# A gated linear recurrence on one core: 128x128 head squares replaced by 64x64 ones in two layouts, and two tiles' inverses in flight

## Chip, core and metric

One core of a Trainium2 chip runs the whole program, in one launch. The metric is device time in microseconds (us) of one execution. A measurement of this kernel can tell a difference of about 0.3% (9 us) from no change.

## What is computed

Two transformer blocks follow each other over 1024 tokens of width 1024. The second one mixes a dilated attention with an RWKV-7 recurrence; the change is in the recurrence alone. For each of 8 heads of 64 channels a 64x64 state is carried over the tokens:

```python
def step(state, inp):
    r_t, w_t, k_t, v_t, kk_t, b_t = inp
    sa = jnp.einsum('bhij,bhj->bhi', state, kk_t)
    state = (state * w_t[:, :, None, :] - sa[..., None] * b_t[:, :, None, :]
             + v_t[..., None] * k_t[:, :, None, :])
    y = jnp.einsum('bhij,bhj->bhi', state, r_t)
    return state, y
```

The outputs y are then normalised per head, scaled, joined by a bonus term and multiplied by a gate.

## The kernel before

The recurrence is computed in chunks of 64 tokens, two chunks to a tile of 128, eight tiles t = 0 to 7. It is one stage of the program; the engines pass a fence before it and one behind it. All its matrices are f32, and the profile shows two instructions of TensorE for one f32 matmul (80 matmuls of line 1838 in a tile are 160 instructions) and one for a transpose.

- **Preparation** (`p_prep` on TensorE, `a_prep`, `v_prep`, `g_prep` on ScalarE, VectorE and GpSimd). For tile t it turns three operands (line 1821), multiplies channels into per-head squares of 128x128 (`products`, line 1828: l, x, ab, ak), and inverts a unit triangular matrix per head in five levels: `four` (line 1838) makes the products m and n of each level, `turn` (line 1847) transposes. The two chunks of a tile lie on the diagonal of each square; masks put zero elsewhere. Between the steps ScalarE copies out of PSUM (line 1904), VectorE subtracts (line 1954), GpSimd masks the next level (line 1966). At the end come p and qs (lines 1877, 1884).
- **Chain** (`p_chain`, `v_chain`). For each chunk: u (line 1990) from the state, an addition on VectorE (2040), the state update s (2001, 2002), two operations on VectorE (2048, 2050). After both chunks the output y (2010, 2011, 2014), copied by ScalarE (2026).
- **Norm** (`v_norm`, `g_norm`, `p_norm`). Head norm of y, the gate (2062), a transposition (433) into the next stage's input.

The order of the work is written out by hand: each of these is a generator, and each engine runs `in_turn`, a piece of each at a time:

```python
for t in range(10):
    in_turn(p_prep(e, w, t) if t < 8 else iter(()), p_norm(e, w, t - 2) if t > 1 else iter(()),
            p_chain(e, w, t - 1) if 1 <= t <= 8 else iter(()))
```

So a level of tile t stands on TensorE's queue beside a piece of the chain of tile t-1, but no level of another tile does. Preparation takes PSUM banks 0 to 3 in a ring (`ab2`), chain and norm banks 4 to 7 (`cb2`); `p_bank` waits until the bank's last reader is done.

Of the kernel before, what the change touches and what calls it, by code (L numbers as in the profile page):

```python
# [10 lines left out]
ACT = mybir.ActivationFunctionType  # L11
# [93 lines left out]
def constants():  # L105
# [15 lines left out]
    lv = []  # L121
    for l in range(6):
        m = 1 << l
        t, s_ = q[:, None], q[None, :]
        lv.append(((t // (2 * m) == s_ // (2 * m)) & ((t // m) % 2 == 1) & ((s_ // m) % 2 == 0)))
    c["lvl"] = np.concatenate([x.astype(f) for x in lv], 1)
    c["slow"] = (same & (q[:, None] > q[None, :])).astype(f)
    c["supt"] = (same & (q[None, :] > q[:, None])).astype(f)
    c["incl"] = (same & (q[None, :] >= q[:, None])).astype(f)
# [89 lines left out]
def program(nc, a, out):  # L219
    ctx = ExitStack()  # L220
    with ctx, nc.allow_non_contiguous_dma(reason="small vectors onto partitions"):
# [46 lines left out]
        lvl = take(768)  # L268
        slow, supt, incl, bones = (take(128) for _ in range(4))
# [1070 lines left out]
        def y_third(e, w):  # L1340
# [7 lines left out]
            for dst, name in ((lvl, "lvl"), (slow, "slow"), (supt, "supt"), (incl, "incl"), (bones, "bones"), (hsel, "hsel")):  # L1348
                e.dma_start(dst, a["c_" + name]).then_inc(*cols_in.mark("cols"))
# [416 lines left out]

        GW, GB = MASK[:, 0:512], MASK[:, 512:1024]
        VT = AF[:, 0:4096].rearrange("p (t d) -> p t d", t=8)
        spare = [AF[:, 4096 + 1024 * j:5120 + 1024 * j] for j in range(12)]
        Tt, T_, XP, Ll, L_ = spare[0:5]  # L1770
        AB = [spare[5], spare[6]]
        AK = [spare[7], spare[8]]
        NB = [spare[9][:, 0:512], spare[9][:, 512:1024]]
        KH = [spare[10][:, 0:512], spare[10][:, 512:1024]]
        PT = [spare[11][:, 0:512], spare[11][:, 512:1024]]
        QS = [T2[:, 0:512], T2[:, 512:1024]]
        KTk, Xv = T3[:, 0:512], T3[:, 512:1024]
        SH = [T4[:, 256 * j:256 + 256 * j] for j in range(4)]
        YB, Y2 = T1[:, 0:512], T1[:, 512:1024]
# [7 lines left out]
        def pj(buf):  # L1787
            return buf.rearrange("p (q j s) -> p q j s", q=2, j=4)

        def b3(b):  # L1790
            return Bk[b].rearrange("p (j s) -> p j s", j=4)

        def mask3(m):
            return m.unsqueeze(1).to_broadcast([128, 4, 128])
# [4 lines left out]
        def pairs(buf):  # L1799
            return buf.rearrange("p (j q d) -> p q j d", j=4, q=2)  # L1800
# [14 lines left out]
        def p_prep(e, w, t):  # L1815
            z, ts_ = t % 2, tok(t)
            w.wait_ge(*ident_in.at("ident"))
            for name, src in (("tkap", KAP), ("tbet", BET), ("tkht", KHT)):
                b = p_bank(w, ab2, (name, t))
                for p in range(4):  # L1820
                    d = e.transpose(Bk[b][:, 128 * p:128 * p + 128], src[:, p, ts_], ident)
                d.then_inc(*pe.mark((name, t)))

            def products(name, l3, r3):
                for q in range(2):
                    b = p_bank(w, ab2, (name, t, q))
                    for j in range(4):
                        d = e.matmul(Bk[b][:, 128 * j:128 * j + 128], l3[64 * q:64 * q + 64, j, ts_], r3[64 * q:64 * q + 64, j, ts_],  # L1828
                                     start=True, stop=True)
                    d.then_inc(*pe.mark((name, t, q)))  # L1830

            def four(name, ready, l4, r4):
                for q in range(2):
                    b = p_bank(w, ab2, (*name, q))
                    for s_, key in ready[q]:
                        w.wait_ge(*s_.at(key))
                    for j in range(4):
                        d = e.matmul(Bk[b][:, 128 * j:128 * j + 128], pj(l4)[:, q, j, :], pj(r4)[:, q, j, :], start=True, stop=True)  # L1838
                    d.then_inc(*pe.mark((*name, q)))

            def turn(name, ready, src):
                for q in range(2):
                    b = p_bank(w, ab2, (*name, q))
                    s_, key = ready[q]
                    w.wait_ge(*s_.at(key))
                    for j in range(4):
                        d = e.transpose(Bk[b][:, 128 * j:128 * j + 128], pj(src)[:, q, j, :], ident)
                    d.then_inc(*pe.mark((*name, q)))
            products("l", KAP, BET)
            products("x", KHT, KAP)  # L1850
            b = p_bank(w, ab2, ("xv", t))
            w.wait_ge(*ve.at(("x", t, 1)))
            w.wait_ge(*vt_in[t // 2].at("v"))
            for h in range(8):
                c = (h % 2) * 512 + (h // 2) * 128
                d = e.matmul(Bk[b][:, 64 * h:64 * h + 64], XP[:, c:c + 128], VT[:, t, 64 * h:64 * h + 64], start=True, stop=True)
            d.then_inc(*pe.mark(("xv", t)))
            products("ab", BET, RHO)
            products("ak", KHT, RHO)
            turn(("tt", t, 0), [(ve, ("t", t))] * 2, T_)  # L1860
            yield
            for l in range(1, 6):
                after = ac if l == 1 else ve
                done = ("tt", t, 0) if l == 1 else ("n", t, l - 1)
                four(("m", t, l), [[(po, ("level", t, l, q)), (after, (*done, q))] for q in range(2)], Ll, Tt)
                yield
                four(("n", t, l), [[(ac, ("m", t, l, q)), (ve, ("t", t)) if l == 1 else (ac, ("tt", t, l - 1, q))] for q in range(2)], T_, XP)
                yield
                if l < 5:
                    turn(("tt", t, l), [(ve, ("n", t, l, q)) for q in range(2)], Tt)  # L1870
                yield
            b = p_bank(w, ab2, ("p", t))
            w.wait_ge(*ac.at(("tkht", t)))
            w.wait_ge(*ve.at(("n", t, 5, 1)))
            for h in range(8):
                q, j = h % 2, h // 2
                d = e.matmul(Bk[b][64 * q:64 * q + 64, 128 * j:128 * j + 128], KTk[:, 64 * h:64 * h + 64], pj(Tt)[:, q, j, :],
                             start=True, stop=True)
            d.then_inc(*pe.mark(("p", t)))
            b = p_bank(w, ab2, ("qs", t))  # L1880
            w.wait_ge(*ac.at(("xv", t)))
            for h in range(8):
                q, j = h % 2, h // 2
                d = e.matmul(Bk[b][:, 64 * h:64 * h + 64], pj(Tt)[:, q, j, :], Xv[:, 64 * h:64 * h + 64], start=True, stop=True)
            d.then_inc(*pe.mark(("qs", t)))

        def a_prep(e, w, t):
            z = t % 2
            if t > 1:
                w.wait_ge(*pe.at(("y", t - 2, 1)))  # L1890
            for name, dst, sc in (("tkap", KTk, 1.0), ("tbet", NB[z], -1.0), ("tkht", KH[z], 1.0)):
                w.wait_ge(*pe.at((name, t)))
                if name == "tkap" and t:
                    w.wait_ge(*pe.at(("p", t - 1)))
                e.activation(dst, Bk[psum.of[(name, t)]], ACT.Copy, scale=sc).then_inc(*ac.mark((name, t)))
            w.wait_ge(*pe.at(("xv", t)))
            if t:
                w.wait_ge(*pe.at(("qs", t - 1)))
            e.activation(Xv, Bk[psum.of[("xv", t)]], ACT.Copy).then_inc(*ac.mark(("xv", t)))

            def four(name, dst):
                for q in range(2):
                    w.wait_ge(*pe.at((*name, q)))
                    e.activation(pj(dst)[:, q], b3(psum.of[(*name, q)]), ACT.Copy).then_inc(*ac.mark((*name, q)))
            four(("tt", t, 0), Tt)
            yield
            for l in range(1, 6):
                if l == 1:
                    w.wait_ge(*pe.at(("xv", t)))
                else:  # L1910
                    w.wait_ge(*pe.at(("n", t, l - 1, 1)))
                four(("m", t, l), XP)
                yield
                yield
                if l < 5:
                    four(("tt", t, l), T_)
                yield
            w.wait_ge(*pe.at(("p", t)))
            e.activation(PT[z], Bk[psum.of[("p", t)]], ACT.Copy).then_inc(*ac.mark(("p", t)))
            w.wait_ge(*pe.at(("qs", t)))  # L1920
            e.activation(QS[z], Bk[psum.of[("qs", t)]], ACT.Copy).then_inc(*ac.mark(("qs", t)))

        def v_prep(e, w, t):
            z = t % 2

            def products(name, dst, mask, negative=False):
# [8 lines left out]
            if t:  # L1935
                w.wait_ge(*po.at(("level", t - 1, 5, 1)))
# [643 lines left out]
```

## Time and profile before

| | |
|---|---|
| median of three runs | 2983.63 us (2975.57 to 2985.05) |
| the profiled execution | 2981.61 us, span 2979.8 us |
| TensorE busy, whole span | 2750.6 us (92%) |
| VectorE, ScalarE, GpSimd busy | 1175.1, 863.4, 458.1 us |
| recurrence, first to last matmul | 1687.6 to 2154.6 us of the span |

Times are counted from the start of the span. PE is TensorE's matmuls and PEld its weight loads, DVE is VectorE, ACT ScalarE, POOL GpSimd. PEclk is the share of TensorE's clock that was granted: 1.00 is 2.4 GHz and 0.50 is 1.2 GHz, the only two levels here; a value between is a mean over a stretch with both. A matmul's duration is longer than the distance to the next one, since they are pipelined; so costs are read from starts.

### The profile page before, as it was taken

To read this page: it belongs to the slowest core of one execution; us is meant where nothing else is said; L and a number is where in the kernel's file an instruction comes from. 1 tells how busy PE (TensorE), PEld (TensorE's weight loads), DVE (VectorE), ACT (ScalarE), POOL (GpSimd) and SP (SyncE) were. 2 spreads that over 40 slices of the span, in tenths; PEclk is the share of its full clock that TensorE was granted. 3 is DMA by queue.
4 is the path that set the end of the run, shared out by engine and by line. 5 is a ranking of instruction groups with operands and counts; after the bars stand their busy time and mean duration, and the time that the engine had idled before them with its cause. 6 is when DMAs were issued, how large, how long until landed. Compare 5 with 4: busy or idle time off the path is not lost.

```text
span 2979.8 us, 34388 instructions
## 1 busy us (share of the span) xinstructions
PE 2750.6 (92%) x14464; PEld 2187.9 (73%) x14464; DVE 1175.1 (39%) x2039; ACT 863.4 (29%) x1586; POOL 458.1 (15%) x386
## 2 busy tenths in 40 slices
PE   7988899999999899899878799999799999999997
PEld 6756855576666678777666588888687888888886
DVE  5257223211111261154366534334345443443345
ACT  4245323211111142255333233222244122112112
POOL 1200110010110001000124324334212001001002
PEclk9989998999999999899988899989799999999998
DMA  4200400122110332000411100000042111111112
GB/s 137 104 5 1 166 0 1 36 85 71 57 57 15 141 108 100 15 1 1 129 28 41 60 1 1 1 1 30 16 152 81 50 50 50 43 50 57 43 43 113
DMA packets 114683, 159.42 MB, mean 54 GB/s; under 512 B 12864, under 2 KB 82112, under 8 KB 113632
## 3 DMA queue, kind: packets, MB, share of 16 engines
q1 hardware_dynamic: 109280, 127.85, 13.4%
q0 software_dynamic: 5248, 29.36, 2.5%
q8 instruction: 114, 1.87, 0.3%
q14 instruction: 41, 0.34, 0.0%
HBM read 127.84 MB, written 29.36 MB: 53 GB/s over the span
## 4 chain that ended last, share of the span: by engine, by line
PE 81%; DVE 10%; ACT 3%; DMA 2%; POOL 2%; issue 1%; SPq 1%; POOLq 0%; DVEq 0%; ACTq 0%
PE PS L396 7%; PE PS L397 6%; PE PS L398 6%; PE PS L412 6%; PE PS L414 6%; PE PS L413 6%; PE PS L752 6%; PE PS L1838 5%; PE PS L423 5%; PE PS L765 4%; PE PS L2348 4%; PE PS L2349 4%; PE PS L2347 4%; PE PS L433 4%; PE PS L1828 1%; DVE Wr L370 1%
## 5 line engine op out<-in xcount | busy, mean ns | idle before, releaser
L396 PE MATMUL PS<-Wr,Ar 128*128 128x512 f32 (+2 forms) x1024 | 414.6, 405 | 41.1 <-DVE Wr L370 20.8
L397 PE MATMUL PS<-Wr,Ar 128*128 128x512 f32 (+2 forms) x1024 | 396.2, 387 | 0.0
L398 PE MATMUL PS<-Wr,Ar 128*128 128x512 f32 (+2 forms) x1024 | 395.9, 387 | 0.0
L412 PE MATMUL PS<-Ar,Wr 128*128 128x512 f32 (+1 forms) x864 | 344.7, 399 | 6.1 <-DVE Ar L452 5.3
L413 PE MATMUL PS<-Ar,Wr 128*128 128x512 f32 (+1 forms) x864 | 340.2, 394 | 0.0
L414 PE MATMUL PS<-Ar,Wr 128*128 128x512 f32 (+1 forms) x864 | 340.0, 394 | 0.0
L370 DVE TENSOR_TENSOR Wr<-RAWS,Wr 128x1024 fp32r<-128x1024 f32 (+2 forms) x150 | 195.9, 1312 | 336.2 <-ACT Wr L358 335.6
L396 PEld LDWEIGHTS PS<-Wr,Ar 128*128 128x128 f32 x1024 | 196.1, 192 | 86.5 <-issue 27.9
L397 PEld LDWEIGHTS PS<-Wr,Ar 128*128 128x128 f32 x1024 | 196.4, 192 | 40.7 <-issue 7.4
L752 PE MATMUL PS<-R 64*128 64x512 f32 (+7 forms) x576 | 210.6, 546 | 15.8 <-DVE C L784 10.1
L398 PEld LDWEIGHTS PS<-Wr,Ar 128*128 128x128 f32 x1024 | 196.0, 191 | 37.1
L2420 DVE TENSOR_TENSOR R<-PS,R 128x512 f32<-128x512 f32 x240 | 160.2, 688 | 104.7 <-PE PS L2349 104.7
L784 DVE CUSTOM_DVE_ANT_0 A<-PS,C 128x128 f32<-128x128 f32 (+7 forms) x160 | 118.6, 756 | 205.2 <-PE PS L752 204.8
L2347 PE MATMUL PS<-Wr,Rr 128*128 128x512 f32 x512 | 199.2, 389 | 0.0
L2348 PE MATMUL PS<-Wr,Rr 128*128 128x512 f32 x512 | 199.2, 389 | 0.0
L2349 PE MATMUL PS<-Wr,Rr 128*128 128x512 f32 x512 | 199.2, 389 | 0.0
L412 PEld LDWEIGHTS PS<-Ar,Wr 128*128 128x128 f32 (+1 forms) x864 | 164.7, 191 | 43.1 <-DVE Ar L452 5.5
L413 PEld LDWEIGHTS PS<-Ar,Wr 128*128 128x128 f32 (+1 forms) x864 | 164.4, 190 | 36.4 <-issue 1.7
L414 PEld LDWEIGHTS PS<-Ar,Wr 128*128 128x128 f32 (+1 forms) x864 | 164.1, 190 | 35.5
L822 ACT ACTIVATE A<-A,C 128x128 f32<-128x128 f32 (+7 forms) x160 | 123.5, 772 | 198.8 <-DVE C L788 198.7
L358 ACT ACTIVATE Wr<-RAWS 128x1024 fp32r<-128x1024 f32 (+2 forms) x150 | 152.4, 1033 | 85.8 <-PE PS L398 59.3
L2372 ACT ACTIVATE C<-PS 128x512 f32<-128x512 f32 x64 | 38.2, 598 | 445.1 <-PE PS L414 444.4
(261 smaller groups left out, 3986.1 us busy)
## 6 DMA issues: line engine op xcount, KB each, us to landing
RAWS<-w_in SPq DMA_DIRECT2D x36, 512.0 KB, 6.4
RAWS<-w_ffn_up SPq DMA_DIRECT2D x32, 512.0 KB, 4.2
RAWS<-w_ffn_down SPq DMA_DIRECT2D x32, 512.0 KB, 3.5
RAWS<-w_in_first SPq DMA_DIRECT2D x25, 512.0 KB, 3.9
Ar<-hlow_kept SPq DMA_DIRECT2D x12, 1024.0 KB, 9.8
hlow_kept<-Ar POOLq DMA_DIRECT2D x2, 4096.0 KB, 13.1
RAWS<-w_out SPq DMA_DIRECT2D x16, 512.0 KB, 5.7
x_kept<-R POOLq DMA_DIRECT2D x16, 512.0 KB, 2.9
```

The source lines that it names most:

```text
L370: e.tensor_tensor(WR[:, o + 1024:o + 1024 + K * c], raw(n), WR[:, o:o + K * c].bitcast(F32), ALU.subtract).then_inc(*ve.mark(("slab", n)))
L396: e.matmul(Bk[b][:, 0:n], AH[:, 2 * j + k, tok(t)], hi[:, k, 0:n], start=j + k == 0, stop=False)
L397: e.matmul(Bk[b][:, 0:n], AH[:, 2 * j + k, tok(t)], lo[:, k, 0:n], start=False, stop=False)
L398: m = e.matmul(Bk[b][:, 0:n], AL[:, 2 * j + k, tok(t)], hi[:, k, 0:n], start=False, stop=end)
L412: e.matmul(Bk[b][0:m, :], hi[:, k, 0:m], AH[:, k, half(s_)], start=k == 0, stop=False)
L413: e.matmul(Bk[b][0:m, :], hi[:, k, 0:m], AL[:, k, half(s_)], start=False, stop=False)
L414: d = e.matmul(Bk[b][0:m, :], lo[:, k, 0:m], AH[:, k, half(s_)], start=False, stop=k == 7)
L752: d = e.matmul(PS[:, 512 * b + n0:512 * b + n1], l_, r_, start=k == 0, stop=k == len(parts) - 1)
L2347: e.matmul(Bk[b], uh, wh, start=j == 0, stop=False)
L2348: e.matmul(Bk[b], uh, wl, start=False, stop=False)
L2349: m = e.matmul(Bk[b], ul, wh, start=False, stop=j == 1)
L2420: e.tensor_tensor(dst, Bk[psum.of[key]], dst, ALU.add).then_inc(*ve.mark(key))
```

## The change

Every 128x128 square becomes two 64x64 squares, one of each chunk, without the zeros beside them. They are held in two layouts: by chunks (chunk on the partition half, heads side by side) and by heads (even and odd heads on the partition halves). A product of two squares lying by chunks comes out by heads, and the next product brings it back, so the matmuls are 64x64 throughout and only T is transposed, for two heads at once. The product l is made in both orientations (one product more). `p_prep` and its counterparts are split into `early` and `late`; a step s now runs the late half of tile s-1, the early half of tile s, the chain of s-2 and the norm of s-3, in 11 steps instead of 10. Buffers of a tile are doubled. The output y is made of a part by chunks (yi) and a part by heads (ys), added on VectorE. The last chunk's state is no longer computed.

```diff
-            for name, src in (("tkap", KAP), ("tbet", BET), ("tkht", KHT)):
...
-            def four(name, ready, l4, r4):
-                for q in range(2):
-                    b = p_bank(w, ab2, (*name, q))
...
-                    for j in range(4):
-                        d = e.matmul(Bk[b][:, 128 * j:128 * j + 128], pj(l4)[:, q, j, :], pj(r4)[:, q, j, :], start=True, stop=True)
...
+        def by_chunk(buf, c, h):
+            return buf[64 * c:64 * c + 64, 64 * h:64 * h + 64]
+        def by_head(buf, c, h):
+            q, j = h % 2, h // 2
+            return buf[64 * q:64 * q + 64, 256 * c + 64 * j:256 * c + 64 * j + 64]
...
+        def p_products(e, w, name, l3, r3, t):
+            for q in range(2):
+                b = p_bank(w, ab2, (name, t, q))
+                for j in range(4):
+                    for c in range(2):
+                        s_ = slice(128 * t + 64 * c, 128 * t + 64 * c + 64)
+                        d = e.matmul(Bk[b][64 * c:64 * c + 64, 64 * j:64 * j + 64], l3[64 * q:64 * q + 64, j, s_],
+                                     r3[64 * q:64 * q + 64, j, s_], start=True, stop=True)
+                d.then_inc(*pe.mark((name, t, q)))
+        def p_to_heads(e, w, key, L, Rr):
+            for c in range(2):
+                b = p_bank(w, ab2, (*key, c))
+                for h in range(8):
+                    q, j = h % 2, h // 2
+                    d = e.matmul(Bk[b][64 * q:64 * q + 64, 64 * j:64 * j + 64], by_chunk(L, c, h), by_chunk(Rr, c, h),
+                                 start=True, stop=True)
+                d.then_inc(*pe.mark((*key, c)))
...
+        def p_late(e, w, t):
+            z = t % 2
+            p_level(e, w, t, 3)
+            p_level_turn(e, w, t, 2)
+            yield
+            p_level_update(e, w, t, 3)
+            p_channels(e, w, "tbet", BET, t)
+            p_channels(e, w, "tkht", KHT, t)
+            yield
...
+            p_to_heads(e, w, ("p", t), KTk[z], Tt[z])
+            p_in_chunks(e, w, "qs", t, Tt[z], Xv[z])
...
+            for h in range(8):
+                for left, right, first in ((AK[z], VT[:, t, :], True), (AB[z], U_, False)):
                     for c in range(2):
                         o = 64 * c
...
+        def steps_of(late, early, chain, norm):
+            for s_ in range(11):
+                yield [part(t) for part, t in ((late, s_ - 1), (early, s_), (chain, s_ - 2), (norm, s_ - 3)) if 0 <= t < 8]
```

Three places of the order are spoken of below. First TensorE in the steady state, before: two levels of one tile (1838, 1847 as above) and a chunk of the chain between them.

```order
L1847 MATMUL PS<-C,A 128x128 x8
L1990 MATMUL PS<-W,A 64x64 x4
L1838 MATMUL PS<-A 128x128 x8
L1990 MATMUL PS<-W,A 64x64 x4
L1838 MATMUL PS<-A 128x128 x8
L2001 MATMUL PS<-W,A 64x64
```

Now, the same place: the end of one step and the beginning of the next (1848 is m and p, 1876 is n, 1886 is xv and qs, 1838 the products, 1865 and 1828 transposes, 2080 is u, 2092 s).

```order
L1848 MATMUL PS<-A 64x64 x16
L1886 MATMUL PS<-W,A 64x64 x16
L1848 MATMUL PS<-A 64x64 x16
L1865 MATMUL PS<-C,A 128x128 x4
L1828 MATMUL PS<-C,R 128x128 x4
L1838 MATMUL PS<-R 64x64 x32
L2080 MATMUL PS<-W,A 64x64 x8
L1876 MATMUL PS<-A 64x64 x16
L1828 MATMUL PS<-C,R 128x128 x8
L1838 MATMUL PS<-R 64x64 x16
L1865 MATMUL PS<-C,A 128x128 x4
L2092 MATMUL PS<-W,A 64x64
```

The full 128x128 matmuls are gone; what is left of that size are transposes, in groups of 4 or 8, between runs of 16 to 32 matmuls of 64x64, and the runs belong to two tiles.

Second, VectorE over the same place, now (2014 subtracts n, 2003 and 2005 mask products, 2021 adds the unit matrix, 2135 makes U, 2178 to 2182 are the norm, 2142 and 2144 the state). The PSUM readers 2014, 2003 and 2005 stand behind pieces of the norm of another tile.

```order
L2003 SCALAR_TENSOR_TENSOR A<-PS,C 128x4x64 x2
L2021 TENSOR_TENSOR A<-A,C 128x512
L2135 TENSOR_TENSOR W<-PS,W 64x4x64 x2
L2178 TENSOR_REDUCE C<-W 128x8
L2180 TENSOR_SCALAR C<-C 128x8
L2182 TENSOR_TENSOR W<-W,C 128x512
L2014 TENSOR_TENSOR A<-A,PS 128x4x64 x2
L2005 TENSOR_TENSOR A<-PS,C 128x4x64 x2
L2142 TENSOR_TENSOR W<-PS,W 128x256
L2144 TENSOR_TENSOR W<-W,C 128x256
```

Before, the same engine's readers were twice as long, and fewer stood behind the norm:

```order
L1954 TENSOR_TENSOR A<-A,PS 128x512 x6
L1933 TENSOR_TENSOR A<-PS,C 128x512 x4
L1942 SCALAR_TENSOR_TENSOR A<-A,C 128x1024
L1931 SCALAR_TENSOR_TENSOR A<-PS,C 128x512 x2
L1933 TENSOR_TENSOR A<-PS,C 128x512 x2
L2082 TENSOR_REDUCE C<-RAWS 128x8
L2084 TENSOR_SCALAR C<-C 128x8
L2086 TENSOR_TENSOR RAWS<-RAWS,C 128x512
```

Third, TensorE after the last qs of the stage, now: the chain of tile 7 has one s (its second is gone) and the gate of tile 6 (2159) between its parts; 2103 and 2112 are yi and ys.

```order
L2093 MATMUL PS<-A 64x64
L2080 MATMUL PS<-W,A 64x64 x8
L2159 MATMUL PS<-W 128x512
L2103 MATMUL PS<-A 64x64 x2
L2103 MATMUL PS<-W,A 64x64 x2
```

Before, two runs of u and two of s stood there, and y in full 128x64 matmuls.

## Rows read from the trace of the kernel before

**Rows 1.** Windows by tile period: engines' busy us (x instructions), PEclk, DMA share, GB/s.

```profile
1849.00:1902.80 53.80, 50.47 (x491) 45.67 (x490) 22.68 (x37) 16.45 (x30) 20.97 (x15) 0.97 0.00 1
2064.40:2119.20 54.80, 51.43 (x482) 46.37 (x480) 24.61 (x39) 15.59 (x29) 22.04 (x16) 0.94 0.11 39
2119.20:2154.60 35.40, 25.07 (x173) 18.53 (x172) 14.64 (x27) 2.38 (x6) 4.23 (x3) 0.53 0.00 1
1687.60:2154.60 467.00, 429.82 (x3920) 387.11 (x3920) 185.58 (x293) 132.82 (x240) 162.74 (x116) 0.91 0.04 12
```

**Rows 2.** Groups by line over the span: xcount, busy us, mean ns, idle before.

```profile
L1838 PE MATMUL PS<-A 128*128 128x128 f32 x1280 | 165.7, 286 | 0.3 <-ACT A L1904 0.3
L1966 POOL TENSOR_TENSOR A<-A,C 128x512 f32<-128x512 f32 x80 | 107.8, 1368 | 125.0 <-PE PS L1838 124.9
L2048 DVE TENSOR_TENSOR W<-PS,W 128x256 f32<-128x256 f32 x16 | 6.8, 422 | 6.4 <-PE PS L2002 6.4
L2026 ACT ACTIVATE RAWS<-PS 128x256 f32<-128x256 f32 x16 | 6.1, 383 | 50.5 <-PE PS L2014 50.5
```

**Rows 3.** Timeline of PE at 1.00: start us, us, line, xcount, idle before.

```profile
1863.38 2.05 PE L1838 MATMUL PS<-A 128*128 128x128 f32 x16
1865.37 0.34 PE L2001 MATMUL PS<-W,A 64*64 64x64 f32 x4
1865.65 0.33 PE L2001 MATMUL PS<-W,A 64*64 64x64 f32 x4
1865.88 0.33 PE L2001 MATMUL PS<-W,A 64*64 64x64 f32 x4
1866.49 1.09 PE L1847 MATMUL PS<-C,A 128*128 128x128 f32 x8
1867.43 0.33 PE L2010 MATMUL PS<-A 128*128 128x64 f32 x2
1879.24 3.86 PE L1838 MATMUL PS<-A 128*128 128x128 f32 x32
1882.98 0.66 PE L1847 MATMUL PS<-C,A 128*128 128x128 f32 x4
...
2119.91 0.96 PE L1990 MATMUL PS<-W,A 64*64 64x64 f32 x16 [0.69 <-ACT W L1921]
```

**Rows 4.** The same view at 0.50.

```profile
1959.96 1.97 PE L1847 MATMUL PS<-C,A 128*128 128x128 f32 x8
1961.86 1.11 PE L1990 MATMUL PS<-W,A 64*64 64x64 f32 x8
1962.91 3.78 PE L1838 MATMUL PS<-A 128*128 128x128 f32 x16
...
2122.65 0.49 PE L2001 MATMUL PS<-W,A 64*64 64x64 f32 x4 [1.78 <-DVE W L2040]
2123.13 0.48 PE L2001 MATMUL PS<-W,A 64*64 64x64 f32 x4
2123.99 0.48 PE L2001 MATMUL PS<-W,A 64*64 64x64 f32 x4
2124.61 2.07 PE L2062 MATMUL PS<-W 96*128 96x512 f32 x2
```

**Rows 5.** Windows around falls and rises of the clock, columns as in rows 1.

```profile
1680.00:1687.60 7.60, 0.01 (x1) 0.04 (x1) 7.46 (x5) 1.99 (x2) 5.11 (x2) 0.50 0.00 0
1926.90:1930.30 3.40, 3.40 (x35) 2.86 (x34) 0.00 (x0) 0.74 (x2) 1.69 (x2) 1.00 0.00 0
1954.40:1971.20 16.80, 16.80 (x91) 15.62 (x90) 8.52 (x14) 3.08 (x6) 6.43 (x5) 0.50 0.01 1
2131.20:2146.80 15.60, 15.55 (x98) 12.08 (x98) 2.14 (x5) 0.77 (x2) 0.00 (x0) 0.50 0.01 1
```

**Rows 6.** Timeline of the last norm and what follows it.

```profile
2145.44 0.69 DVE L2082 TENSOR_REDUCE C<-RAWS 128x8 f32<-128x512 f32 x1 [11.24 <-ACT RAWS L2026]
2153.48 1.12 PE L433 MATMUL PS<-C,W 128*128 128x128 f32 x4 [6.57 <-DVE W L2118]
```

More of the change, by code:

```diff
@@ L267, in program @@
         MASK = take(1024)
-        lvl = take(768)
-        slow, supt, incl, bones = (take(128) for _ in range(4))
+        grow2 = C[:, top[0]:top[0] + 1024]
+        lvl = take(384)
+        supt, incl, eye2 = (take(64) for _ in range(3))
+        bones = take(128)
+        take(320)
         hsel = take(2)
@@ new lines, in p_in_chunks, with p_early @@
+        def p_in_chunks(e, w, name, t, L, Rr):
+            banks = [p_bank(w, ab2, (name, t, c)) for c in range(2)]
+            for h in range(8):
+                for c in range(2):
+                    d = e.matmul(Bk[banks[c]][64 * c:64 * c + 64, 64 * h:64 * h + 64], by_chunk(L, c, h),
+                                 Rr[64 * c:64 * c + 64, 64 * h:64 * h + 64], start=True, stop=True)
+                    if h == 7:
+                        d.then_inc(*pe.mark((name, t, c)))
+        def p_early(e, w, t):
+            z = t % 2
+            w.wait_ge(*ident_in.at("ident"))
+            p_channels(e, w, "tkap", KAP, t)
+            p_products(e, w, "lt", BET, KAP, t)
+            p_products(e, w, "l", KAP, BET, t)
+            yield
+            p_products(e, w, "x", KHT, KAP, t)
+            p_level_turn(e, w, t, 0)
+            yield
+            p_level(e, w, t, 1)
@@ L1852, in p_prep @@
             w.wait_ge(*ve.at(("x", t, 1)))
             w.wait_ge(*vt_in[t // 2].at("v"))
[L1854 to L1860, printed above, removed]
-            yield
@@ L1872, in p_prep @@
[L1872 to L1887, printed above, removed]
-            z = t % 2
-            if t > 1:
[L1890 to L1905, printed above, removed]
-            yield
[L1907 to L1921, printed above, removed]
@@ new lines, in v_masked @@
+        def v_masked(e, w, name, t, dst, mask, negative=False):
+            for q in range(2):
+                b = psum.of[(name, t, q)]
+                w.wait_ge(*pe.at((name, t, q)))
+                if negative:
+                    m = e.scalar_tensor_tensor(pairs(dst)[:, q], fours(b), -1.0, mask4(mask), ALU.mult, ALU.mult)
+                else:
+                    m = e.tensor_tensor(pairs(dst)[:, q], fours(b), mask4(mask), ALU.mult)
+                m.then_inc(*ve.mark((name, t, q)))
@@ L1983, in p_chain @@
                 n, o = 2 * t + c, 64 * c
-                for q in range(2):
-                    b = p_bank(w, cb2, ("u", n, q))
-                    w.wait_ge(*ve.at(("state", n)))
-                    w.wait_ge(*ac.at(("qs", t)))
-                    w.wait_ge(*ve.at(("ak", t, 1)))
-                    for j in range(4):
-                        d = e.matmul(Bk[b][o:o + 64, 64 * j:64 * j + 64], PT[z][64 * q:64 * q + 64, 128 * j + o:128 * j + o + 64],
+                banks = [p_bank(w, cb2, ("u", n, q)) for q in range(2)]
@@ L1991, in p_chain @@
+                w.wait_ge(*ve.at(("state", n)))
+                w.wait_ge(*ac.at(("p", t, c)))
+                for j in range(4):
+                    for q in range(2):
+                        d = e.matmul(Bk[banks[q]][o:o + 64, 64 * j:64 * j + 64], by_head(PT[z], c, 2 * j + q),
                                      SH[n % 4][64 * q:64 * q + 64, 64 * j:64 * j + 64], start=True, stop=True)
-                    d.then_inc(*pe.mark(("u", n, q)))
-                    if q == 0:
-                        yield
+                        if j == 3:
+                            d.then_inc(*pe.mark(("u", n, q)))
@@ L2016, in p_chain @@
-                d.then_inc(*pe.mark(("y", t, q)))
-                yield
-        def a_chain(e, w, t):
-            for _ in range(6):
-                yield
-            for q in range(2):
-                w.wait_ge(*pe.at(("y", t, q)))
-                if t:
-                    w.wait_ge(*ve.at(("y3", t - 1)))
-                e.activation(pairs(YB)[:, q], Bk[psum.of[("y", t, q)]][:, 0:256].rearrange("p (j d) -> p j d", j=4),
-                             ACT.Copy).then_inc(*ac.mark(("y", t, q)))
-                yield
+                        d = e.matmul(Bk[banks[c]][o:o + 64, 64 * h:64 * h + 64], by_chunk(left, c, h),
+                                     right[o:o + 64, 64 * h:64 * h + 64], start=first, stop=not first)
@@ new lines, in p_chain @@
+                        if h == 7 and not first:
+                            d.then_inc(*pe.mark(("yi", t, c)))
+            banks = [p_bank(w, cb2, ("ys", t, q)) for q in range(2)]
+            for c in range(2):
+                for j in range(4):
+                    for q in range(2):
+                        o = 64 * c
+                        d = e.matmul(Bk[banks[q]][o:o + 64, 64 * j:64 * j + 64], RHO[64 * q:64 * q + 64, j, 128 * t + o:128 * t + o + 64],
+                                     SH[(2 * t + c) % 4][64 * q:64 * q + 64, 64 * j:64 * j + 64], start=True, stop=True)
+                        if c == 1 and j == 3:
+                            d.then_inc(*pe.mark(("ys", t, q)))
@@ L2030, in v_chain, with a_chain @@
+            pe.note(("y", t))
+        def a_chain(e, w, t):
+            for _ in range(4):
+                yield
+            if t > 1:
+                w.wait_ge(*ve.at(("y3", t - 2)))
+            a_halves(e, w, "yi", t, YB[t % 2])
         def v_chain(e, w, t):
```

395 lines of the change are left out of this document (230 added, 165 removed).

## The prediction

> **What bounds the kernel now.** I read the windows first, cut at the recurrence's own tiles. A tile takes 53.8 us, TensorE is busy for 50.5 of them, VectorE for 22.7, GpSimd for 21.0, ScalarE for 16.5 [rows 1]. So TensorE's work is the bound, and the waits that a second tile in flight could fill come to 53.8 - 50.5 = 3.3 us of a tile. The stage runs from 1687.6 to 2154.6, 467.0 us: seven tile periods, the last tile's preparation (54.8) and a tail of 35.4 in which chain and norm of tile 7 stand alone [rows 1]. The groups by line come next: line 1838 has 1280 instructions, 160 a tile [rows 2]. Its 128x128 matmuls follow each other every (1882.98 - 1879.24)/32 = 117 ns at the full clock [rows 3], 18.7 us of a tile, on squares of which half is zero.
>
> The third view is the timeline at the two levels of the clock, because a 64x64 instruction's price depends on it. At 1.00, where two column halves take turns (s, lines 2001 and 2002), eight instructions go from 1865.65 to 1865.88: 28.75 ns each [rows 3]. At 0.50 sixteen go from 2123.13 to 2123.99: 53.75 ns each [rows 4]. One 128x128 instruction gives way to two of 64x64. The reader should see that this pays only at the same clock: 117 ns against 2 x 28.75 = 57.5 is a gain of two, but at 0.50 the two cost 107.5, nearly the 117 again.
>
> The last view is the clock, window by window [rows 5]. The stage is entered at 0.50, after 7.6 us with TensorE idle. In 2131.2 to 2146.8 TensorE is busy for 15.55 of 15.60 us, on s, on y (128x64 and 64x64) and on the gate, and stays at 0.50. From 1926.9 to 1930.3 it was busy all the time on y and fell to 0.50 right behind. From 1954.4 to 1971.2 it was busy without a gap, in part on 64x64 matmuls of u, and rose only behind a run of full 128x128 ones. What the change leaves for this stage is of the first kind: 64x64 matmuls, and 36 transposes a tile in groups of 4 or 8. I therefore forecast that the clock stays at 0.50 through the stage, where before it had 0.91 on the mean [rows 1].
>
> TensorE: Matmul & The Clock Gate (the Trainium skill), Part 1, says otherwise: the default is throttled, a busy engine releases the clock, and idleness brings the throttle back. By that rule the changed stage, busier than before, would run at 2.4 GHz, and the sum would be that of rival two. The windows of a TensorE busy without a gap at 0.50 speak against it [rows 5].
>
> **The change part by part, at 0.50.** A tile has 24 runs of 16 matmuls that are 64x64, or 768 instructions: lt, l, x, ab, ak (160), m and n of five levels (320), xv, p and qs (96), u, s, yi and ys (192). It has 36 transposes (before 56), the gate's two instructions, and eight places where a group of full-size work stands between small ones.
>
> - Early and late half: 576 x 53.75 ns = 31.0 us. 32 transposes at (1961.86 - 1959.96)/8 = 237 ns are 7.6 us [rows 4]. Six changes of shape: s took 2124.61 - 2122.65 = 1.96 us where 32 x 53.75 ns are 1.72, so leaving the small shape costs 0.24 [rows 4]; entering it cost, at 1.00, (1865.37 - 1863.38) - 16 x 0.117 = 0.12 [rows 3]. I take 0.35 for both, 2.1 us. Together 40.7 us.
> - Chain: 192 x 53.75 ns = 10.3 us. u and ys take turns between row halves, which no row shows instruction by instruction. The nearest is u itself: sixteen in a row, eight of one row half and eight of the other, had a busy time of 0.96 us at 1.00 [rows 3], 60 ns each, against (1962.91 - 1961.86)/8 = 131 ns on one half alone at 0.50, or 66 at twice the clock [rows 4]. Those durations include the last one's length, so the halves do overlap, and I charge the same 53.75.
> - Norm: the gate's 2.07 us, four transposes of 0.95, two changes of shape of 0.7: 3.7 us.
>
> A steady tile is thus 40.7 + 10.3 + 3.7 = 54.7 us against 53.8. **Nothing is gained in the steady state**; the gain is at the ends. Before the tail begins there are eight preparations (325.6), seven chains (72.1) and six norms (22.2), 419.9 us. At the start the first tile is alone: its second level waits for two subtractions of 0.42 and a mask of 1.37 on GpSimd, its updates for copies of 0.38 each [rows 2]; some 4 us. The tail is now: u 0.9, U on VectorE 1.0, the one s 1.96, state 1.3, u and U 1.9, the gate's rest 1.0, yi and ys 96 x 53.75 ns = 5.2 and one change, ys added 1.0, and then the norm as it was, 2145.44 to 2154.60, 9.2 us [rows 6]: about 24 us against 35.4.
>
> 419.9 + 4 + 24 = 447.9 us against 467.0: **-19 us**. The profiled execution took 2981.6 us, so 2962.5; the median of the three runs is 2.0 above it, so 2964.5, and I say 2964.
>
> What else moves costs nothing here. VectorE's reads of PSUM shrink from 128x512 to 128x256, 422 ns each [rows 2]; 22 of them, the four of u and the norm come to some 17 us of a tile, ScalarE's copies to some 15, GpSimd's five masks of 1.37 and its norm to 12, all under 54.7. They hide behind TensorE; without that cover they would cost what rival three says. The constants' transfers get smaller and lie before the stage. The mixer's input, which waits for ak of tile 7, is now released some 5 us before the last qs, with the whole tail ahead of its use.
>
> Both ends of the one uncertain price: with 53.75 ns and only 0.24 a change (60 changes in all) -26 us, 2957. If every run pays what s paid alone, 1.96/32 = 61 ns, in place of the changes: 6112 x 7.5 ns - 21 = +25, or 2989. I take the lower pitch because runs of 16 to 32 follow each other here without a change between them, as the middle of s does. 2957 to 2989 is this case's own range.
>
> **Rivals.**
>
> - *One: the clock rises in part of the stage.* For it: groups of eight transposes stand next to each other twice a step, and twelve transposes with some products behind them were what the old stage began with before its clock rose. Against it: in the new stage 64x64 runs follow each group. At 1.00 a tile would take 768 x 28.75 ns = 22.1, transposes at 0.94/8 [rows 3] 4.2, gate 1.0, changes 8 x 0.32 = 2.6: 29.9 us, 24.8 less than at 0.50. One to five tiles' worth of it gives 2939 to 2840; with three, 2890.
> - *Two: the clock is at 1.00 throughout.* 8 x 24.8 = 198 us less; with TensorE twice as fast the levels' way over VectorE and ScalarE begins to show, for which I give back 2 us a tile: 2784. For it: TensorE has no gap of its own left to fall into. Against it: the stage begins at 0.50, and rows 5.
> - *Three, slower: the four banks become the bound.* Preparation of both tiles draws on the ring of banks 0 to 3, and a tile now takes 44 turns of it. At 0.50 a run fills a bank in 0.86 us, so its reader has some 2.6 us until the ring comes round. VectorE's readers stand behind pieces of another tile's norm, two 0.69 us operations [rows 6] and a wait for GpSimd. If TensorE stands 1 us for a bank in each of the four slots that have such a piece, that is 4 us a tile, 32 in all: 2964 + 32 = 2996. It decides from 19/8 = 2.4 us a tile on. Against it: my walk through the slots finds the reader late by less than the ring allows.
> - That the change does not do what it says, two tiles not overlapping, is bounded by the 3.3 us a tile of today's waits, and at 0.50 TensorE has none to fill; it is no case of its own.
>
> **How the numbers follow.** Clock low: 0.60, of which 0.43 is faster by over 0.3% (9 us), 0.15 within it, 0.02 slower. Rival one 0.17 and two 0.10 are faster. Rival three 0.13, slower. Faster 0.43 + 0.17 + 0.10 = 0.70; same 0.15; slower 0.15. The range leaves out rival two, the ends of rival one and half of three: 2860 to 2998.
>
> **What would show it.** PEclk in the stage's slices: 5 if right, 9 if rival two. The spacing of m and n instructions: 54 ns or 29. The length of a step, first matmul of m at level 3 to the next: about 54 us, against 30 for rival two. TensorE's waits inside the stage: under 1 us a tile if right; for rival three, waits on VectorE ahead of the products and updates. The tail behind the last qs: 24 us. The prediction is wrong if the clock rises for more than a tile's time, or if a 64x64 run at 0.50 is not near 54 ns.

## The result, and the profile after

The changed kernel takes 2801.98 us (median of four runs, 2801.37 to 2804.88) against 2984.34 beside it: a ratio of 0.9377, 95% interval 0.9358 to 0.9397, or 182 us less. The forecast was 2964, its range 2860 to 2998: the sign was right, the size was outside the range. The profiled execution took 2804.88 us, its span is 2803.1.

First the same view as [rows 1], the windows: the stage, two steps of it (a step from one first transpose of a tile to the next), and the tail behind the last qs.

```profile
1688.50:1977.20 288.70, 254.94 (x6416) 221.62 (x6416) 132.20 (x307) 109.14 (x240) 87.35 (x68) 0.84 0.06 20
1752.70:1791.30 38.60, 36.01 (x807) 31.54 (x806) 16.60 (x38) 14.86 (x32) 11.60 (x10) 0.73 0.01 3
1826.70:1857.60 30.90, 27.50 (x808) 24.31 (x807) 16.42 (x38) 13.29 (x31) 11.52 (x10) 1.00 0.02 4
1953.20:1977.20 24.00, 12.07 (x175) 8.45 (x169) 15.49 (x30) 3.38 (x7) 5.21 (x4) 0.75 0.20 80
```

The stage takes 288.7 us, where [rows 1] had 467.0: 178 of the 182 us are here. VectorE's and GpSimd's work in it fell as well (185.6 to 132.2 and 162.7 to 87.4), but neither was the bound. A step at the full clock takes 30.9 us, one with half of its time at 0.50 takes 38.6; a tile took 53.8 before. The tail is the 24 us that the prediction had.

The clock is the second thing to see. In the page's 40 slices the stage is slices 25 to 29, and they read 8, 7, 9, 8 and 8 (PEclk of the profile after), not the 5 of the forecast:

```profile
PEclk9989998999999999999998988798899999999998
```

From the clock's records, it is at 0.50 for 85.8 of the 280.3 us from 1688.5 to 1968.8, in 12 spells (stretches at 0.50) of 3.4 to 13.7 us. Third, the price of a small matmul. The stage is entered at 0.50, as forecast, and its first work there is the products (timeline of TensorE, columns as in [rows 3]):

```profile
1688.51 1.09 PE L1828 MATMUL PS<-C,R 128*128 128x128 f32 x4 [12.33 <-DVE R L1692]
1689.53 3.30 PE L1838 MATMUL PS<-R 64*64 64x64 f32 x96
1692.76 0.66 PE L1865 MATMUL PS<-C,A 128*128 128x128 f32 x4
```

96 instructions go in 1692.76 - 1689.53 = 3.23 us, 33.6 ns each; 53.75 were charged. Fourth, the waits of TensorE in the stage's steady part (1714 to 1950):

```profile
PE PS L1876 <- DVE A L2014: 6.5, 6, 1.4
PE PS L1838 <- DVE A L2014: 5.5, 5, 1.1
PE PS L1848 <- ACT A L1949: 3.0, 4, 0.8
PE PS L1876 <- ACT A L1953: 2.0, 2, 1.5
```

The longest sum is 12 us, on line 2014, VectorE's subtraction of n. Its place is shown by VectorE's timeline and TensorE's, just ahead of a fall of the clock:

```profile
1804.69 0.77 DVE L2135 TENSOR_TENSOR W<-PS,W 64x256 f32<-64x256 f32 x2 [2.97 <-PE PS L2080]
1805.49 0.20 DVE L2194 RECIPROCAL C<-C 128x8 f32<-128x8 f32 x1
1805.73 0.69 DVE L2196 TENSOR_TENSOR W<-W,C 128x512 f32<-128x512 f32 x1
1806.33 0.68 DVE L2204 TENSOR_TENSOR RAWS<-A,C 128x512 f32<-128x512 f32 x1
1807.05 0.75 DVE L2014 TENSOR_TENSOR A<-A,PS 128x256 f32<-128x256 f32 x2
```

```profile
1807.53 1.01 PE L1876 MATMUL PS<-A 64*64 64x64 f32 x32 [1.30 <-DVE A L2014]
1808.37 0.47 PE L2092 MATMUL PS<-W,A 64*64 64x64 f32 x4
```

Three pieces of another tile's norm (2194 to 2204, 1.6 us) stand ahead of the subtraction. TensorE stands 1.30 us for it, and at 1808.4 the clock falls. The windows before that fall, behind it, and in another spell at 0.50:

```profile
1805.00:1808.40 3.40, 2.10 (x80) 1.91 (x75) 3.30 (x10) 0.49 (x1) 1.82 (x2) 1.00 0.00 0
1808.40:1818.70 10.30, 10.30 (x136) 7.78 (x132) 2.26 (x6) 2.73 (x6) 3.63 (x3) 0.50 0.01 2
1770.90:1784.50 13.60, 13.60 (x205) 11.08 (x203) 3.09 (x8) 2.73 (x6) 4.21 (x4) 0.50 0.00 1
```

Hence two theories of where the 159 us between forecast (447.9) and measurement (288.7) of the stage come from. Two words for them: a quarter is what a 64x64 matmul addresses, the row half given by the half of the partitions that it reads and the column half by the half that it writes; a stand is a time in which TensorE waits. **Shape:** neighbouring runs in different quarters overlap, and not only the two quarters that take turns inside a run, so the small matmuls are cheaper than charged at either clock. **Clock:** it is not the small shape that brings the clock down; in the steady part it falls behind places where TensorE stands, and comes back. The rivals: that the gain is of two tiles in flight, and that the clock hangs on the shape after all.

### The profile page after: what moved, and what is told of

The parts are those of the page before. It is cut to its first block, busy times and chain, and to the rows that moved or that the text cites. A ratio compares the mean times of both kernels' runs of the same rounds, so it can differ in the third digit from the quotient of the medians.

```text
span 2803.1 us, 39349 instructions
## 1 busy us (share of the span) xinstructions
PE 2575.1 (92%) x16960; PEld 2021.8 (72%) x16960; DVE 1121.2 (40%) x2053; ACT 839.8 (30%) x1586; POOL 382.8 (14%) x338
## 4 chain that ended last, share of the span: by engine, by line
PE 81%; DVE 11%; ACT 4%; DMA 2%; issue 1%; POOL 1%; SPq 0%; POOLq 0%; DVEq 0%; ACTq 0%
PE PS L400 7%; PE PS L402 7%; PE PS L401 7%; PE PS L416 7%; PE PS L418 7%; PE PS L417 7%; PE PS L756 6%; PE PS L427 5%; PE PS L769 4%; PE PS L2451 4%; PE PS L2449 4%; PE PS L2450 4%; PE PS L437 4%; PE PS L1848 1%; DVE Wr L374 1%
```

## The experiments

Unless said otherwise, the edits are made in the changed kernel, and the ratios are to the kernel before.

**One tile in flight.** Late and early half of the same tile in one step, chain and norm a step later, so that the second tile is gone and the small squares stay.

```diff
+        def both(early, late):
...
-            for s_ in range(11):
-                yield [part(t) for part, t in ((late, s_ - 1), (early, s_), (chain, s_ - 2), (norm, s_ - 3)) if 0 <= t < 8]
+            for s_ in range(10):
+                yield [part(t) for part, t in ((both(early, late), s_), (chain, s_ - 1), (norm, s_ - 2)) if 0 <= t < 8]
```

> Only one tile's inverse in flight: the late half of a tile follows its early half in the same step, chain and norm one step earlier, 10 steps; shapes and layouts as changed. Theory A (the 64x64 shape is what pays, since runs in different row halves of TensorE overlap and cost less than I charged): most of the gain stays; TensorE waits longer between levels, some 5 to 15 us a tile, so 2840 to 2920 us. Theory B (the two tiles in flight are what pays, the shape alone is worth little): back to 2950 or more.

Measured: 2811.87 us (2804.12 to 2820.19), ratio 0.9419 (0.9401 to 0.9438). So, as the changed kernel is ordered, the two tiles in flight are worth some 10 us of the 182, and the small squares with what comes with them the rest. TensorE waits more often here, but mostly in short pieces (waits from 1688 to 1960, below), and the stage is at 0.50 for 44.8 us, not 85.8. A step at 1.00 takes 32.1 us against 30.9. One tile together with the better order found below was not run, so what the second tile is worth there stays open.

```profile
PE PS L1876 <- ACT A L1953: 17.2, 25, 0.7
PE PS L1876 <- ACT A L1949: 5.9, 6, 1.0
PE PS L1848 <- DVE A L2014: 5.8, 8, 1.3
```

**All four quarters in turn.** Products, m, p and n take turns between all four quarters, matmul by matmul; in the changed kernel two quarters take turns for a run of 16 instructions, and then the other two. The edit of the products (m, p and n are edited likewise):

```diff
...
-            for q in range(2):
-                b = p_bank(w, ab2, (name, t, q))
-                for j in range(4):
-                    for c in range(2):
+            banks = [p_bank(w, ab2, (name, t, q)) for q in range(2)]
+            for j in range(4):
+                for c in range(2):
+                    for q in range(2):
...
```

> The products, m and p, and n take turns between all four 64x64 quarters instruction pair by pair, into both banks at once, in place of one row half after the other. Theory A (quarters of different row halves work at the same time): the spacing in these runs at 0.50 goes from 34 to 43 ns now to about 27, at 1.00 from 25 to some 20, and the time falls by 5 to 25 us, to 2777 to 2797. Theory B (only column halves overlap; the low mean spacing has another cause): spacing as now or nearer 54 at 0.50, and 2802 or slower, since both halves of a product are ready only at its end.

Measured: 2798.22 us (2793.15 to 2802.76), ratio 0.9364 (0.9349 to 0.9379). The time hardly moves, and the 2777 to 2797 of theory A are missed; the spacing does move, below what was expected (the table under the next run has it). What TensorE saves it loses in stands, behind the same readers, and the stage is at 0.50 for 58 us:

```profile
PE PS L1878 <- DVE A L2017: 10.8, 11, 1.6
PE PS L1838 <- DVE A L2017: 8.6, 5, 1.7
PE PS L1849 <- ACT A L1952: 8.4, 5, 1.7
```

**One quarter at a time.** The other direction: eight instructions in one quarter, then eight in the next.

```diff
...
-                for j in range(4):
-                    for c in range(2):
+                for c in range(2):
+                    for j in range(4):
...
```

> The changed kernel with the 64x64 products, m, p and n in another order inside each run of 16 instructions: first the eight of one quarter of the array, then the eight of the next, in place of taking turns; 480 of a tile's 768 small instructions. If it is the turns between quarters that make a small instruction cheap (25 ns from start to start at 1.00, 34 to 43 ns at 0.50 in the changed kernel), these fall back towards what one quarter alone takes, 66 ns at 1.00 and 131 ns at 0.50: 480 x 41 ns = 20 us of a tile at 1.00, 157 us in all, 2960 us; if the clock falls with them, as the prediction had it, a tile takes up to 480 x 92 = 44 us more, and the time is above 3000 us. Rival: TensorE begins instructions of the next runs while those of one quarter still wait, so that the order inside a run matters little: spacing under 40 ns at 1.00, 2800 to 2870 us.

Measured: 2845.61 us (2844.99 to 2848.14), ratio 0.9527 (0.9507 to 0.9546): 44 us more than the changed kernel, and not the 157 first expected; it is the rival on record, with a spacing of some 40 ns. The order costs, yet less than one quarter alone would. At the entry, at 0.50, the same 96 instructions take 1698.34 - 1691.94 = 6.40 us, 66.7 ns each, twice the 33.6 of the changed kernel:

```profile
1690.92 1.09 PE L1828 MATMUL PS<-C,R 128*128 128x128 f32 x4 [12.33 <-DVE R L1692]
1691.94 6.47 PE L1838 MATMUL PS<-R 64*64 64x64 f32 x96
1698.34 1.12 PE L1865 MATMUL PS<-C,A 128*128 128x128 f32 x4
```

Mean ns from one start to the next of the same line, without a wait between them, over the stage, at 1.00 / at 0.50:

| | quarter alone first | changed kernel | four in turn |
|---|---|---|---|
| products | 38.9 / 65.8 | 25.1 / 33.6 | 15.1 / 27.0 |
| m, p | 41.5 / 71.5 | 24.8 / 43.4 | 15.7 / 26.4 |
| n | 39.3 / 68.2 | 23.2 / 37.7 | 16.0 / 26.9 |
| yi, the same in all three | 29.9 / 53.9 | 29.0 / 54.0 | 29.7 / 54.7 |

That is the shape theory: the price follows the number of quarters that instructions near to each other address. yi, which takes turns between two quarters only (they differ in both halves), has the 29 and 54 of [rows 3, 4] in every one.

The same run speaks on the clock. Its small matmuls are the thinnest stream of the three, and still the clock is at 1.00 for 238 us on end, with TensorE busy for 229.35 of them:

```profile
1736.00:1974.00 238.00, 229.35 (x5349) 212.41 (x5345) 111.82 (x247) 92.30 (x200) 69.40 (x55) 1.00 0.01 3
1818.90:1855.30 36.40, 34.99 (x808) 32.18 (x806) 17.44 (x38) 13.63 (x31) 11.52 (x10) 1.00 0.01 3
```

So the small shape does not bring the clock down once it is up. TensorE is slower here, its readers are in time, and the waits on the subtraction are down to 2 x 2.4 us.

It may yet hold back the rise. Ahead of those 238 us stands the longest spell at 0.50 of all runs of the changed stage, 27.3 us with TensorE nearly always busy:

```profile
1708.40:1735.70 27.30, 26.36 (x315) 24.41 (x316) 4.07 (x9) 6.95 (x15) 5.48 (x5) 0.50 0.01 2
```

From 1716 to 1920 spells last 3.4 to 13.7 us in the changed kernel and 3.4 to 6.8 with four quarters in turn, but 3.4 to 6.8 also with one tile in flight, where the matmuls are those of the changed kernel. So what sets the length of a spell is not shown.

**The norm out of the readers' way.** On VectorE and GpSimd the norm's pieces come first in a slot, where VectorE stands idle anyway, and only the gate's piece last.

```diff
-            for parts in steps_of(lambda t: v_late(e, w, t), lambda t: v_early(e, w, t), lambda t: v_chain(e, w, t),
-                                  lambda t: v_norm(e, w, t)):
-                in_turn(*parts)
+            for s_ in range(11):
+                in_turn(*(part(e, w, t) for part, t in ((v_norm, s_ - 3), (v_late, s_ - 1), (v_early, s_), (v_chain, s_ - 2),
+                                                       (v_norm_gate, s_ - 3)) if 0 <= t < 8))
...
```

> VectorE's pieces of the norm that stand ahead of the next slot's PSUM readers are moved to the front of their slot, where the engine waits for TensorE anyway; GpSimd's squares likewise. If TensorE's waits on L2014 come from the norm standing ahead, they go (12 us in the stage), and if the clock's falls follow those waits, the time at 0.50 (85 us of the stage) shrinks too: 2760 to 2785. If the falls have nothing to do with the waits: 2790 to 2795, with as much time at 0.50 as before.

Measured: 2764.03 us (2759.93 to 2769.45), ratio 0.9251 (0.9236 to 0.9266), 38 us less than the changed kernel. TensorE's instructions and their order are the same. The waits on the subtraction are 3.7 us in place of 12, and the stage is at 0.50 for 17.6 us in place of 85.8, none of it between 1714 and 1918. Waits in that stretch, then windows of the stage, a step and the stretch:

```profile
PE PS L1876 <- DVE A L2014: 2.5, 6, 0.5
PE PS L2092 <- DVE W L2135: 1.6, 2, 1.1
PE PS L1838 <- DVE A L2014: 1.2, 5, 0.2
```

```profile
1692.80:1934.50 241.70, 222.94 (x6416) 197.03 (x6416) 137.48 (x307) 109.72 (x240) 88.38 (x68) 0.95 0.07 24
1784.00:1811.70 27.70, 26.94 (x807) 23.93 (x806) 17.32 (x38) 13.52 (x31) 11.73 (x10) 1.00 0.01 4
1714.00:1918.00 204.00, 196.72 (x5928) 175.49 (x5922) 121.52 (x276) 100.27 (x220) 79.13 (x61) 1.00 0.04 13
```

The stage takes 241.7 us, 47.0 less than in the changed kernel's profile, of which the waits on the subtraction are about 8. In all, TensorE's idle time falls by 15 us and its busy time, for the same 6416 instructions, by 32 (254.94 to 222.94).

**Five banks for the preparation**, three for the chain. Are the waits a want of banks?

```diff
-            ab2.set((0, 1, 2, 3))
-            cb2.set((4, 5, 6, 7))
+            ab2.set((0, 1, 2, 3, 4))
+            cb2.set((5, 6, 7))
```

> Five PSUM banks for the preparation and three for chain and norm, in place of four and four; all else as changed. If TensorE's waits on L2014 are for a bank, they shrink by a turn of the ring (0.5 to 1 us each, 11 of them), and waits of the chain's ring may appear: 2785 to 2805. If they are for the data itself: 2802, the same waits.

Measured: 2794.81 us (2785.1 to 2796.73), ratio 0.9347 (0.9328 to 0.9365). The products' wait shrinks from 5.5 to 3.1 us, that of n stays at 6.5, and ys now waits for ScalarE. The 7 us are less than these runs can tell from none (the intervals overlap), and a bank more doesn't mend a reader that comes late:

```profile
PE PS L1876 <- DVE A L2014: 6.5, 5, 1.3
PE PS L1838 <- DVE A L2014: 3.1, 5, 0.7
PE PS L2112 <- ACT RAWS L1943: 3.1, 4, 0.8
```

**Does a stand bring the clock down?** With the norm first, where the clock is up, a stand was put in: sums on VectorE that nothing reads, right ahead of the subtraction of n at level 4, one of them a tile, or three.

```diff
+                if l == 4 and q == 0:
+                    for i in range(1):
+                        w.wait_ge(*vt_in[t // 2].at("v"))
+                        w.wait_ge(*ve.last())
+                        e.tensor_reduce(st[:, 320 + 8 * i:328 + 8 * i], VT[:, t, :].rearrange("p (h d) -> p h d", h=8), AX.X,
+                                        ALU.add).then_inc(*ve.mark())
                 w.wait_ge(*pe.at(("n", t, l, q)))
```

> Norm first (2764 us, 17.6 us of the stage at 0.50), and in each tile one sum on VectorE, of v over 64 columns, 0.69 us, which nothing reads, right ahead of the subtraction of n at level 4. TensorE already waits 0.45 us for that subtraction once a step, so it now stands 1.1 to 1.2 us there. If a stand costs only its own length: 8 x 0.7 = 5.6 us more, 2770, and the clock stays at 1.00 in the steady part. If it is such stands behind which the clock falls (in the changed kernel's steady part it fell behind stretches of 3.4 us in which TensorE was busy for 1.9 to 2.5): several new spells at 0.50 of some 7 us, each costing some 3 us beyond the stand: 2775 to 2795, 40 us and more of the stage at 0.50. A stand of 1.1 us may be too short for that.

> The same with three such sums in each tile, 2.1 us: TensorE stands some 2.5 us once a step. If a stand costs only its own length: 8 x 2.1 = 17 us more than norm first, 2781, with the clock at 1.00. If the clock falls behind each of them for some 7 to 10 us, in which TensorE's work takes 1.6 to 2 times as long: 8 x (2.1 + 3.5) = 45 us, 2800 to 2815, and 70 to 100 us of the stage at 0.50, as in the changed kernel (85).

Measured: one sum 2778.8 us (2774.51 to 2782.51), ratio 0.9299 (0.9285 to 0.9313); three sums 2809.68 us (2807.96 to 2811.16), ratio 0.9401 (0.9388 to 0.9414). With one, 15 us for 5.6 us of sums; from 1770 to 1900 TensorE stands 1.15 to 1.24 us five times, the clock falls behind two of them (1800.5 to 1810.7, 1861.9 to 1872.1), and the stage is at 0.50 for 44.8 us. With three, 46 us for 17, and 85.8 us at 0.50: a stand of 1.9 us has no fall behind it, and each of the five of 2.6 to 3.0 us from 1780 on has one within it or up to 1.6 us behind it. Waits of the second one, a window ahead of a fall and the spell behind it, and its stage:

```profile
PE PS L1876 <- DVE A L2020: 15.7, 7, 3.0
```

```profile
1849.00:1852.40 3.40, 0.60 (x24) 0.61 (x26) 3.13 (x7) 0.00 (x0) 2.54 (x3) 1.00 0.01 2
1852.40:1866.10 13.70, 13.70 (x211) 11.18 (x204) 2.61 (x7) 3.25 (x7) 1.27 (x1) 0.50 0.01 2
1698.40:1984.10 285.70, 251.53 (x6416) 218.76 (x6416) 153.11 (x331) 111.39 (x241) 88.20 (x68) 0.84 0.06 20
```

This shows by a cause put in that stands bring the clock down: TensorE's work and order unchanged, a stand added, and the clock falls, more often behind the longer stands of the second run. TensorE's busy time for the same 6416 instructions is 251.53 us against 222.94 with the norm first, 28.6 us more for 85.8 - 17.6 = 68.2 us more at 0.50, 0.42 us each. The changed kernel has the same 68.2 us beyond norm first, and 32.0 us more of busy time: that much of the 47 us between their stages goes with the clock, and 15 with TensorE standing.

A stand is not enough by itself, though: in the version with all three edits, below, TensorE stands 1.62 us in each of four steps and the clock stays at 1.00 throughout (its timeline, then its window):

```profile
1820.70 0.69 PE L1878 MATMUL PS<-A 64*64 64x64 f32 x32 [1.62 <-DVE A L2017]
1703.70:1911.90 208.20, 178.65 (x6092) 154.34 (x6092) 123.22 (x279) 100.61 (x229) 84.36 (x63) 1.00 0.03 11
```

What else decides stays open.

**Combinations with norm first:** with five banks; with four quarters in turn; with both. The edits are those above.

> The norm's pieces first on VectorE and GpSimd, and five PSUM banks for the preparation, three for the chain. Norm first alone gave 2764 us, with 17.6 us of the stage at 0.50 left, five banks alone 2795 against 2802. If both mend the same waits on VectorE's readers, there is little left for the fifth bank: 2758 to 2768. If they mend different ones, the 7 us add up: 2757 or less. If the three banks of the chain become the wait (u, yi and ys waiting for ScalarE's and VectorE's readers), 2770 or more.

> The norm's pieces first, and the products, m, p and n over all four quarters in turn. The four quarters alone brought the spacing of these instructions down from 25 to 15 ns at 1.00 and yet only 4 us, as TensorE's waits on readers of PSUM grew. With the norm out of the readers' way: if TensorE's work still bounds a step, 480 x 9.5 ns = 4.6 us of a tile, 8 tiles 36 us less than 2764, so 2728. If by then the way of the levels over VectorE and ScalarE bounds it, the waits take it back: 2755 to 2770, with waits of TensorE in the stage of some 20 us and more.

> Norm first, four quarters in turn, five banks for the preparation. Two banks are now taken at once for each group, so four banks hold only two groups in flight and the fifth is half of a third. If banks are the wait of the four quarters, this is faster than four quarters with norm first alone by 5 us and more; if it is the order of the readers, within 3 us of it. Between 2720 and 2760 us.

Measured: 2764.44 us (2758.31 to 2765.13), ratio 0.9248 (0.9229 to 0.9266); 2765.77 us (2761.42 to 2766.32), ratio 0.9253 (0.9237 to 0.927); 2758.5 us (2756.83 to 2761.94), ratio 0.9234 (0.9217 to 0.925). All three intervals overlap that of norm first alone. By the words of its expectation, the third, 7 us under the second, points to the banks; but 7 us are under the 9 that a measurement can tell. A step with four quarters in turn (windows):

```profile
1785.40:1814.10 28.70, 24.28 (x808) 20.77 (x808) 17.48 (x38) 13.50 (x32) 12.78 (x11) 1.00 0.01 3
```

TensorE is busy for 24.28 of 28.70 us, against 26.94 of 27.70: it has less to do and no longer bounds the step. That points to the way of a level over VectorE, ScalarE and GpSimd, none of which is busy for more than 17.5; that it is this way was not tried by shortening it. TensorEngine Tiling (Array Packing) (the Trainium skill), PSUM Bottleneck, warns that with TensorE sped up by tiling the copies out of PSUM may become the limit. The trace agrees so far as 4.4 us of a step are now idle, most of it behind VectorE's subtraction and ScalarE's copies. Norm first beats both kernels, and the other two edits add nothing that these runs can tell.

## Why the prediction was wrong

- **The price at 0.50, the first step that failed.** "576 x 53.75 ns" took two quarters in turn as all the overlap there is. [Rows 3, 4] showed no more than that: s with two column halves, and u with eight instructions of one quarter behind another's eight; the prediction read an overlap there too and charged 53.75 all the same. Where only two quarters take turns, that was right (below); products, m, p and n overlap with the run behind them as well. Measured at 0.50 the preparation's 576 cost 160 x 33.6 + 192 x 43.4 + 160 x 37.7 + 64 x 52.8 = 23.1 us and not 31.0: 8 x 7.9 = 63 us. Even with the clock low throughout, the forecast should have been about 2901, an estimate from these spacings.
- **"The clock stays at 0.50", the second, and the larger.** The other 159 - 63 = 96 us are what is left, and go in the main with the clock, at 1.00 for 194.5 of 280.3 us. The evidence was stretches in which TensorE was busy and the clock low [rows 5], and from them the shape was made the cause. The changed kernel has such stretches as well (13.60 us of 13.60, above), and yet rises behind each, with no full 128x128 matmul but the transposes. One quarter at a time held 1.00 for 238 us on small matmuls. A busy stretch at 0.50 says nothing of how long it lasts; what ends a spell after 3.4 us in one place and after 13.7 or 27.3 in another stays open. So does one fall of [rows 5]: in 1926.9 to 1930.3 TensorE was busy all the time, on y, and no stand is there to explain it.
- **The rule that was set aside.** TensorE: Matmul & The Clock Gate (the Trainium skill), Part 1, has it that a busy engine releases the clock and idleness brings the throttle back. On falls the traces agree, but for the one on y and for the stands without a fall: each run with longer stands had more time at 0.50, where the order of TensorE's work was the same (17.6, 44.8 and 85.8 us for none, one and three sums). On rises it says too little: a TensorE busy without a gap stayed at 0.50 for 16.8 us in the kernel before [rows 5] and for 13.6 in the changed one. So these stretches were read rightly; they did not show that the clock stays low.
- **Rival one is what happened,** the clock up in part of the stage, but for more than its five tiles' time: 194.5 us are some six steps.
- **Rival two's tile was near.** 29.9 us, and 2 for waits; a step at 1.00 took 30.9, of which 3.4 idle. Without these stands it is 27.7, as small matmuls go at some 25 ns and not 28.75: 576 x 3.7 ns = 2.1 us. Its total of 2784 (its terms add up to 2782) is missed by the spells at 0.50; norm first, at 2764, has 17.6 us of them.
- **Rival three's mechanism was there,** in the place named: VectorE's readers behind the norm's pieces. The walk through the slots, which found them in time, went by a TensorE at 0.50; at 1.00 they are late. It cost 12 us of waits, 1.5 a tile, and by the clock some 30 more, an estimate from the busy times above. It didn't decide the sign, since the clock was up for two thirds of the stage.
- **Right:** the stage entered at 0.50; the chain's price (192 at 0.50: u 52.6, s 59, yi 54.0, ys 42.6 ns, together the 10.3 us that were charged); next to nothing outside the stage. The tail of 24 us is partly luck: yi and ys took 4.4 us and not 5.5, and a wait of 2.4 us ahead of ys, for VectorE's gate (2214), was not in the sum. The bound of 3.3 us a tile, 26 in all, on what a second tile can give is not contradicted (some 10), but it was tried only in the order that makes TensorE stand.

## What to carry to other kernels

When one large matmul gives way to several small ones, look which quarters neighbouring instructions address, and measure the spacing for that very order: here it ranged from 15 to 41 ns at the full clock for the same work. A faster TensorE moves the bound towards whoever reads PSUM, and a reader late by 1 us can cost more than this 1 us, since the clock may fall behind the stand (here behind two of five stands of 1.2 us, and behind all five of 2.6 and more); so order the reading engine's queue first, with work that nobody waits for put where that engine is idle. Do not take a low clock in one stretch as a property of the work in it: ask what TensorE did before it fell.

## What was not expected of the hardware

Runs of different lines interleave on TensorE where they address different quarters. In the program's order all 32 products come ahead of u; in the changed kernel's timeline, the first u starts while products are still to start:

```profile
1793.27 0.27 PE L2080 MATMUL PS<-W,A 64*64 64x64 f32 x1
1793.32 0.28 PE L1838 MATMUL PS<-R 64*64 64x64 f32 x3
1793.38 0.22 PE L2080 MATMUL PS<-W,A 64*64 64x64 f32 x1
```

With one quarter at a time the starts of neighbouring lines alternate in the same way, which is the likely reason that its runs come to 39 ns at 1.00 and not to 66, half of the 131 at 0.50 of [rows 4]; no run takes the neighbours away to show it.

The same two operations of the norm on VectorE take 0.69 and 0.68 us in the changed kernel (2196 and 2204, above), and 1.61 and 1.76 where norm first puts them beside GpSimd's masks (2052); VectorE's, then GpSimd's timeline there:

```profile
1792.42 1.61 DVE L2196 TENSOR_TENSOR W<-W,C 128x512 f32<-128x512 f32 x1
1793.95 1.76 DVE L2204 TENSOR_TENSOR RAWS<-A,C 128x512 f32<-128x512 f32 x1
```

```profile
1792.20 1.28 POOL L2052 TENSOR_TENSOR A<-A,C 128x512 f32<-128x512 f32 x1 [4.12 <-PE PS L1848]
1793.70 1.47 POOL L2052 TENSOR_TENSOR A<-A,C 128x512 f32<-128x512 f32 x1 [0.21 <-PE PS L1848]
```

They lose 2 us a step to it, at a time when nobody waits for VectorE, so it costs the kernel nothing that shows. In both rows GpSimd's operation began first, and VectorE's ends some 0.55 us behind it. Beside a GpSimd operation that begins after it, VectorE loses nothing: 2204 keeps its 0.68 us in the changed kernel, where GpSimd's 2230 starts 0.17 us behind it. That points to the neighbour that began first and not to the operands, but no run took GpSimd's masks away to prove it.
